# Pooling input and gates of a hybrid decoder step projected in turned form, with the merge in the layout of the output projection

### Which function is being tuned?

```python
h = rmsnorm(x, g_mix)                       # (264, 1024)
q, f, i, g, u, gate_a, gate_b = split(h @ w_in)          # 7 x 1024 columns
o = hgrn2(silu(q), 1 - f', i, log f')       # chunks of 32 for the prompt, one recurrence step for the samples
o = rmsnorm(o per head, hg_norm) * silu(g)
d = windowed_mean(u, w) - u                 # w = 2, 4, 8, 16 for the 4 groups of 256 columns; causal
y = concat(d[group] @ w_pool[group]) * pool_scale
merged = sigmoid(gate_a) * o + sigmoid(gate_b) * y
x = x + merged @ w_out
x = x + moe_top4_of_32(rmsnorm(x))          # clamped SwiGLU, 32 x 3 matrices of 1024 x 1024 (403 MB)
x = x + sigmoid(rmsnorm(x) @ w_pg) * (p @ w_pp);  y = rmsnorm(x)
# also returned: the HGRN2 states and the last 15 rows of u of every sequence
```

### What does the change do?

The four blocks g, gate_a, u, gate_b (8 chunks of `w_in`) are projected turned, as q and f are, all 264 rows in one product; their sample products go. The pooled means are formed on VectorE by shifted additions along the free axis of `uT`; the samples' older rows still go through a small product (`bo`). The last rows of `u` that are returned are turned back (`ur`). The HGRN2 output, normalised in rows, is turned by transposes (`oT`), and multiplied by the two gates and the norm's gain in turned form (`GT`). `w_pool` is now the stationary operand, so `ypT` comes out turned, and `mT` is formed on VectorE slice by slice. Gains become one value per partition. The first eight granule loads wait for the first matmul of `ypT`; the loads of the samples' state wait for the sixth q block.

```diff
-    for n in range(2):
-        chunk("g", n, n, "vv")
-    chunk("ga", 0, 0, "vv")
+    jobs += [(("gT", c), c % 4, "v") for c in range(KD)]
+    jobs += [(("gaT", c), c % 4, "a") for c in range(4)]
...
+    for n in range(4):
+        jobs += [(("dS", n // 2, n % 2, c), 4 + c, "v") for c in range(4)]
+        jobs += [(("uT", c), c % 4, "a") for c in (2 * n, 2 * n + 1)]
...
-    jobs += [(("mT", 2, 0), 1, "a"), (("mT", 0, 0), 2, "a"), (("mT", 0, 1), 3, "a")]
+    jobs += [(("gbT", c), c % 3, "a") for c in range(4)]
+    jobs += [(("ur", half), 6 + half, "a") for half in range(2)]
+    jobs += [(("bo",), 3, "v")]
+    jobs += [(("oT", t, half), 4 + 2 * t + half, "v") for t in range(2) for half in range(2)]
+    jobs += [(("gbT", c), c % 3, "a") for c in range(4, KD)]
+    jobs += [(("ypT", c), (c + 4) % 8, "v") for c in range(KD)]
...
     # SyncE
-            sp.wait_ge(s_ust, 32)
-            for n, at_ in enumerate((2, 3, 4, 5, 6, 15, 16, 17)):
-                load_first(at_, n + 1)
+            for at_ in (2, 3, 4, 5, 6, 15, 16, 17):
+                load_first(at_, 8)
...
     # GpSimd
+            wait_filled(pool, ("q", 5))
             for b in range(NS):
                 pool.dma_start(s0[:, b], state_hgrn[0, b].rearrange("h k v -> k h v")).then_inc(ld["s0"], 16)
...
     # TensorE
+            def turned_blocks(tag, kind, blocks):
+                for c in blocks:
+                    name, w = (tag, c), w_slot[chunk_no[(kind, c // 4)] % NSLOT]
+                    wait_chunk(chunk_no[(kind, c // 4)])
+                    begin(name)
+                    for k in range(KD):
+                        ins = pe.matmul(job_bank(name)[:, 0:T], w[:, k, (c % 4) * P:(c % 4 + 1) * P], hT[:, k, :],
+                                        start=(k == 0), stop=(k == KD - 1))
+                    fill_done(ins, name)
...
-            chunk("g", 0)
-            chunk("g", 1)
-            chunk("ga", 0)
+            turned_blocks("gT", "g", range(KD))
+            turned_blocks("gaT", "ga", range(4))
...
-            sample_rows("g", (6, 7, 8, 9))
-            chunk("ga", 1)
+            turned_blocks("gaT", "ga", range(4, KD))
...
-            chunk("gb", 0)
-            sample_rows("u", (10, 11, 12, 13))
-            chunk("gb", 1)
...
+            turned_blocks("gbT", "gb", range(4))
...
+                    ins = pe.transpose(job_bank(name)[0:BUF + NS, j * P:(j + 1) * P],
+                                       uT[:, 4 * half + j, 16 + SEQ - BUF:16 + T], ident)
...
+            begin(("bo",))
             for c in range(KD):
-                pe.matmul(o[:, 0:144], u[:, 0, cc], band0[g], start=True, stop=True, skip_group_check=True).then_inc(s_used, 1)
-                pe.matmul(o[:, P:SEQ], u[:, 1, cc], band1[g], start=False, stop=True, skip_group_check=True)
-                ins = pe.matmul(o[:, SEQ:T], bufrows[:, cc], selw[:, g, :], start=True, stop=True)
...
+                pe.matmul(bank[3][:, c * NS:(c + 1) * NS], bufrows[0:NS * BUF, c * P:(c + 1) * P],
+                          selw[0:NS * BUF, c // 2, :], start=True, stop=True)
+            pe.wait_ge(s_flat, 1)
...
+                    turn_half_rows("oT", o_rows, t, half)
+            turned_blocks("gbT", "gb", range(4, KD))
+            pe.wait_ge(ld["wpool"], 16)
+            pe.wait_ge(s_pooled, 1)
+            for c in range(KD):
+                name, g = ("ypT", c), c // 2
+                begin(name)
+                for k in range(2):
+                    ins = pe.matmul(job_bank(name)[:, 0:T], wpool[:, g, k, (c % 2) * P:(c % 2 + 1) * P],
+                                    dT[:, 2 * g + k, :], start=(k == 0), stop=(k == 1))
...
                     for k in range(slices):
+                        pe.wait_ge(s_merged, k + 1)
...
     # VectorE
             for n in range(2):
                 for b in range(4 * n, 4 * n + 4):
                     new_state(b)
-                gate_chunk("g", n)
+                gate_blocks(range(4 * n, 4 * n + 4))
...
+            for g, w in enumerate(WINDOWS):
+                two, src, shift = slice(2 * g, 2 * g + 2), uT[:, 2 * g:2 * g + 2], 1
+                for n in range(g + 1):
+                    lo = 2 * shift - 1
+                    step(dve.tensor_tensor(sums[n % 2][:, :, lo:272], src[:, :, lo:272], src[:, :, lo - shift:272 - shift],
+                                           ALU.add))
+                    src, shift = sums[n % 2], 2 * shift
+                dve.scalar_tensor_tensor(dT[:, two, w - 1:SEQ], src[:, :, 15 + w:272], 1.0 / w, uT[:, two, 15 + w:272],
+                                         ALU.mult, ALU.subtract)
...
+            dve.memset(stat[:, 30:31], 0.0).then_inc(s_pooled, 1)
...
+            for c in range(KD):
+                name = ("ypT", c)
+                wait_filled(dve, name)
+                wait_drained(dve, ("gbT", c))
+                drain_done(dve.scalar_tensor_tensor(gbT[:, c, :], job_bank(name)[:, 0:T], pscale[:, c:c + 1], gbT[:, c, :],
+                                                    ALU.mult, ALU.mult), name)
                 wait_drained(dve, name)
-                dve.tensor_tensor(og[lanes(t), t, :], og[lanes(t), t, :], gb[lanes(t), t, :], ALU.add)\
-                   .then_inc(s_merged, 1)
+                dve.tensor_tensor(mT[:, c, :], mT[:, c, :], gbT[:, c, :], ALU.add).then_inc(s_merged, 1)
```

More of the change, by code:

```diff
@@ L79, in bank_jobs @@
         jobs.append((("kT", n // 2, n % 2), 5 + (n + 1) % 3, "a"))
[L80 to L84, removed]
-    jobs += [(("o", t, half), 4 + 2 * t + half, "v") for t in range(2) for half in range(2)]
[L86 to L94, removed]
-    jobs += [(("mT", 2, 0), 1, "a"), (("mT", 0, 0), 2, "a"), (("mT", 0, 1), 3, "a")]
+    jobs += [(("gaT", c), c % 4, "a") for c in range(4, KD)]
+    for n in range(4):
+        jobs += [(("dS", n // 2, n % 2, c), 4 + c, "v") for c in range(4)]
+        jobs += [(("uT", c), c % 4, "a") for c in (2 * n, 2 * n + 1)]
+    jobs += [(("o", t, half), 4 + 2 * t + half, "v") for t in range(2) for half in range(2)]
+    jobs += [(("gbT", c), c % 3, "a") for c in range(4)]
[4 more added lines that the diff above has]
+    jobs += [(("ypT", c), (c + 4) % 8, "v") for c in range(KD)]
     jobs += [(("x1", 2, j), 4, "v") for j in range(4)]
-    jobs += [(("mT", 1, 0), 5, "a"), (("mT", 1, 1), 6, "a")]
     jobs += [(("x1", 0, 0), 7, "v"), (("x1", 0, 1), 0, "v")]
@@ L172, in build @@
         gfin_rows = view(OG + P, 2 * P)
+        gain_rows = view(OG + 3 * P, P)
         lbt = view(take(32), 32)
-        hgn = view(take(P), P)
+        PS = take(P)
+        pscale, hgn = view(PS, KD), view(PS + KD, 1)
         br_b = view(take(NE), NE)
@@ L207, in build @@
         v = rows3(V)
-        og = rows3(OG)
+        GT = heads(OG)
+        o_rows = rows3(R + 8192)
         tmp = [view(TMP + n * HALF, HALF) for n in range(2)]
-        u = rows3(HG)
-        gb = rows3(HG + 3072)
+        sig = [view(TMP + n * T, T) for n in range(3)]
+        uT = view(G0, KD * (T + 16)).rearrange("p (k t) -> p k t", k=KD)
+        sums = [view(BAND, 544).rearrange("p (k t) -> p k t", k=2),
+                view(G0 + KD * (T + 16), 544).rearrange("p (k t) -> p k t", k=2)]
+        share = view(BAND + 1024, 64).rearrange("p (g t) -> p g t", g=4)
+        urows = view(HG + 2048, D, BUF + NS)
+        gbT = heads(HG + 3072)
         dT = heads(HG + 6144)
@@ L215, in build @@
         bufrows = view(V, D)
-        pscale_b = view(G0, D)
-        wpool = view(G12, 2048).rearrange("p (g k n) -> p g k n", g=4, k=2)
+        wpool = view(HG, 2048).rearrange("p (g k n) -> p g k n", g=4, k=2)
         wout = view(R + 8 * GRAN, 8192).rearrange("p (k n) -> p k n", k=KD)
-        band0 = [view(BAND + g * 144, 144) for g in range(4)]
-        band1 = [view(BAND + 4 * 144 + g * P, P) for g in range(4)]
         h2 = rows3(OG)
@@ L291, in build @@
         s_sczero = sem("score_buffer_zeroed")
-        s_ogp = sem("output_gate_times_norm_gain")
+        s_gsg = sem("output_gate_sigmoid")
+        s_gaf = sem("merge_gate_applied")
+        s_flat = sem("sample_output_normalised")
         s_qm = sem("sample_queries_ready")
@@ L394, in build @@
         last_use = [("q", 3), ("q", 7), ("f", 3), ("f", 7), ("v", "s", 3), ("v", 1, 1),
-                    ("g", "s", 3), ("g", "s", 3), ("g", "s", 3), ("ga", 1, 1)]
+                    ("gT", 3), ("gT", 7), ("gaT", 3), ("gaT", 7)]
         rows_of = state_pool.rearrange("o b j d -> (o b j) d")
-        tmp_jobs = [("g", n, t) for n in range(2) for t in range(2)] + [("ga", 0, 0), ("ga", 0, 1)]
-        tmp_jobs += [("g", "s", j) for j in range(4)] + [("ga", 1, 0), ("ga", 1, 1)]
-        tmp_jobs += [("o", t, half) for t in range(2) for half in range(2)]
+        o_jobs = [("o", t, half) for t in range(2) for half in range(2)]
         def turned_bank(name, dst, copy):
@@ L589, in _ @@
                 pool.dma_start(new_hgrn_sample[0, b].rearrange("h k v -> k h v"), s0[:, b]).then_inc(s_snst, 16)
```

(218 more changed lines are left out.)

58 lines of the change are left out of this document (15 added, 43 removed).

### Where does the old version spend its time?

How to read it: one execution, slowest core, us unless ns; L and a number is a source line. 1 busy time by engine, 2 the same in 40 slices (tenths; PEclk the granted TensorE clock), 3 DMA queues, 4 the chain that set the end, 5 groups by cost and what they waited for, 6 DMA issues and landing times.

```text
span 1292.2 us, 15566 instructions
## 1 busy us (share of the span) xinstructions
PE 1224.3 (95%) x6207; PEld 553.2 (43%) x6207; DVE 332.7 (26%) x649; ACT 173.8 (13%) x431; POOL 73.4 (6%) x168
## 2 busy tenths in 40 slices
PE   7999999999999999999898999989898989899996
PEld 6855445456433343433334243433333333434244
DVE  3154344043311212212121221211121212112224
ACT  3136203121100100001010000000000100001013
POOL 8021020210000000000000000000000000000001
PEclk9999999999999999999999999999999999999998
DMA  9847282594989999999999999999999999999971
GB/s 332 294 143 244 87 291 67 204 388 174 417 356 422 421 421 421 421 422 422 422 422 422 422 422 422 422 422 422 422 422 421 421 422 422 422 421 421 421 289 36
DMA packets 80051, 461.55 MB, mean 357 GB/s; under 512 B 8181, under 2 KB 9377, under 8 KB 31112
## 3 DMA queue, kind: packets, MB, share of 16 engines
q1 hardware_dynamic: 74512, 445.18, 84.2%
q0 software_dynamic: 3424, 11.28, 2.8%
q10 hardware_dynamic: 2072, 4.49, 1.1%
HBM read 455.00 MB, written 6.39 MB: 357 GB/s over the span
## 4 chain that ended last, share of the span: by engine, by line
PE 76%; DMA 21%; DVE 2%; issue 1%; SPq 0%; ACT 0%; POOLq 0%; POOL 0%; DVEq 0%
PE bank L1159 37%; DMA arena<-in_w_down_dram 19%; PE bank L714 11%; PE bank L1214 5%; PE bank L760 4%; PE bank L1067 3%; DMA arena<-in_w_up_dram 2%; PE bank L1077 1%; PE bank L1269 1%; PE bank L737 1%; PE bank L1180 1%; PE bank L1287 1%; PE bank L938 1%; PE bank L914 1%; DVE arena L2021 1%; PE bank L1085 1%
## 5 line engine op out<-in xcount | busy, mean ns | idle before, releaser
L1159 PE MATMUL bank<-arena 128*64 128x512 f32 x3072 | 677.1, 595 | 36.9 <-DMA arena<-in_w_up_dram 25.1
L1159 PEld LDWEIGHTS bank<-arena 128*64 128x64 f32 x3072 | 221.5, 137 | 474.0 <-issue 468.8
L714 PE MATMUL bank<-arena 128*128 128x512 f32 x320 | 140.0, 595 | 0.0
L714 PEld LDWEIGHTS bank<-arena 128*128 128x128 f32 x320 | 60.0, 190 | 74.6 <-issue 73.9
L2033 DVE TENSOR_TENSOR arena<-bank,arena 128x512 f32<-128x512 f32 (+1 forms) x92 | 59.0, 682 | 73.1 <-PE bank L1214 72.8
L1214 PE MATMUL bank<-arena 128*128 128x512 f32 (+1 forms) x192 | 75.0, 602 | 0.0
L1067 PEld LDWEIGHTS bank<-arena 128*128 128x128 f32 x512 | 62.7, 196 | 25.4 <-issue 25.2
L2015 DVE TENSOR_SCALAR arena<-bank 128x512 f32<-128x512 f32 x32 | 20.6, 686 | 196.7 <-PE bank L1159 196.7
L2026 DVE COPY arena<-bank 128x512 f32<-128x512 f32 x16 | 11.1, 692 | 230.9 <-PE bank L1159 230.9
L1067 PE MATMUL bank<-arena 128*128 128x128 f32 x512 | 68.8, 288 | 0.0
L1997 DVE TENSOR_SCALAR arena<-bank 128x512 f32<-128x512 f32 x32 | 20.6, 686 | 179.9 <-PE bank L1159 179.9
(11 more groups left out here) (257 smaller groups left out, 729.8 us busy)
## 6 DMA issues: line engine op xcount, KB each, us to landing
arena<-in_w_gate_dram SPq DMA_DIRECT2D x128, 1024.0 KB, 26.5
arena<-in_w_up_dram SPq DMA_DIRECT2D x128, 1024.0 KB, 26.6
arena<-in_w_down_dram SPq DMA_DIRECT2D x126, 1024.0 KB, 26.2
arena<-in_w_in_dram SPq DMA_DIRECT2D x14, 2048.0 KB, 12.5
out_dram<-arena POOLq DMA_DIRECT2D x9, 512.0 KB, 5.4
arena<-in_state_hgrn_dram POOLq DMA_DIRECT2D x8, 512.0 KB, 13.0
arena<-sample_values ACTq DMA_DIRECT2D x8, 512.0 KB, 7.5
arena<-in_w_out_dram SPq DMA_DIRECT2D x4, 1024.0 KB, 8.3
```

The lines of the kernel that those rows point to most:

```text
L714: ins = pe.matmul(job_bank(name)[:, :], hT[:, k, toks(t)], w[:, k, :], start=(k == 0), stop=(k == KD - 1))
L1159: ins = pe.matmul(out[c][hp(one), :], src[:, k * P + CAP * one:k * P + CAP * one + CAP], w[one][:, j, halves(c)], start=(first and k == 0) ...
```

### How fast was the old version?

| | |
|---|---|
| median of 3 runs | 1295.34 us (1292.96 to 1296.7) |
| profiled execution, its own time | 1293.95 us |
| its span from first to last instruction | 1292.2 us |
| TensorE matmuls busy | 1224.3 us (95%) |
| VectorE, ScalarE, GpSimd busy | 332.7, 173.8, 73.4 us |
| HBM read | 455.00 MB, 357 GB/s over the span |
| mean granted TensorE clock | 0.997 |

### What happened to the run time?

Change in run time: -0.34%.

| | before | after |
|---|---|---|
| median of 20 runs | 1294.39 us (1292.3 to 1297.65) | 1290.3 us (1285.05 to 1296.88, without one of 6198.89) |
| ratio to before, 95% interval | | 0.9966 (0.9955 to 0.9978) |
| profiled execution, its own time | 1293.95 us | 1288.42 us |
| its span | 1292.2 us | 1286.7 us |
| TensorE matmuls busy | 1224.3 us | 1213.5 us |

By the ratio the kernel became faster by 0.34%, about 4.4 us, where 14.5 were forecast; the medians differ by 4.1 us. One execution of the 20 took 6198.89 us; it is left out of the comparison, and no run here explains it.

A forecast was written before the change was run, and what follows sets the result against it. TensorE was taken to set the pace up to the output projection, with the expert loop behind it at 422 GB/s. Savings of 11.7 + 5 - 2, about 14.5 us, gave 1281 us, range 1274 to 1289 us.

The forecast's parts named there:

- the two sample passes that go: In the turned projections: two sample passes of 7.05 us each go, against 2.4 us more for eight turned chunks.
- TensorE sets the pace up to the output projection: Before the expert loop: TensorE sets the pace, and the end should move by as much as the output projection moves.
- Turned projections: Eight chunks of g, gate_a, u, gate_b: 14.3 us each against 14.0; with two sample passes gone, 11.7 us saved.
- g's banks come round after four blocks: In the g blocks: VectorE drains the first bank at about 122 us, TensorE wants it at about 120; 2 us lost.
- The stretch from pooling to the output projection: First band product to first prompt product: 20.5 us becomes 15.5, about 5 plus 10.5 for eight output blocks; 5 us saved.
- Pooling on VectorE costs nothing: Behind the head norms: about 13 us of pooling, hidden under 33 us of gate blocks and transposes, costs nothing.
- Loads of expert weights (granules of 1 MB) that start later cost nothing: Ahead of the expert loop: granule loads start later, but places were full before the experts began, so nothing counted.

### Why the prediction missed the size

The change made the kernel faster by 4.4 us of 1294.39 (ratio 0.9966, 0.9955 to 0.9978); 1281 us was forecast, with a range of 1274 to 1289, and 1290.3 came. The direction was right, and the two sample passes that go were the main source of the gain, as forecast. The main cause of the small outcome is a new wait: TensorE stood still for 6.7 us in all before banks (the eight buffers that its products are written to) with g blocks that VectorE had not yet drained, and went on at half the clock behind the longer wait, for 1.5 us more. With the g blocks spread over eight banks in place of four used twice, and nothing else changed, the waits were gone and the kernel took 1280.84 us, ratio 0.9893 (0.9878 to 0.9907), by the ratio about 13.8 us faster than before. The forecast of 14.5 had counted 2 us of waiting that this kernel does not have, so the other terms of the sum came out nearly 3 us short.

Step by step:

- *TensorE sets the pace up to the output projection, and the end moves as much as that projection moves.* Right. The output projection's first product for the prompt rows (the first prompt product from here on) came 5.48 us sooner (270.15 to 264.67) and the span ended 5.5 us sooner; the 1022 us behind that product stayed.
- *Turned projections (blocks of weights stationary, all rows streaming past) save 11.7 us: 2.4 us more for eight chunks, 14 us less for two sample passes.* Nearly right. With g over eight banks, where no wait disturbed them, a turned product took 115.9/256 = 0.453 us, against 0.447 for q and f, so the eight chunks cost 1.5 us more than counted.
- *g's banks come round after four blocks, and VectorE drains the first only behind four sample states (the recurrence steps of four samples): 2 us lost.* This is the step that failed. It priced the first round, rightly (2.09 us), and stopped there. The second round meets the same thing: the first gate_a block takes the bank of the fifth g block, which VectorE drains behind the other four sample states. That wait was 4.59 us, and the blocks behind it cost another 1.5 us at a granted clock of 0.50. In the kernel before, gate_a's first chunk, the third in this stretch, fell on banks that had been drained by 123 us, so the late drain at 135.77 us held nobody up.
- The drain was also later than in the trace of before, at 140.50 us, and most of that the change did through the loads: with no sample pass of g to follow, a weight slot came free about 40 us sooner and a second one after it, and their loads of 2 MB ran beside the broadcasts of the sample values, which then landed in 10.3 us in place of 6.8. With those loads held back the broadcasts landed in 6.7 us, the wait ahead of gate_a was 0.81 us, and the kernel took 1284.84 us (ratio 0.992, 0.9904 to 0.9936). With those loads held back and g over eight banks it took 1281.22 us, no better than with the banks alone: the loads harm only through the banks. The Trainium skill, "DMA: Bandwidth & Descriptors", section "Issuing engines are not separate DMA queues", says that DMAs begun by different engines end on the same 16 DMA engines and interleave; the two landing times agree, though the broadcasts are issued by ScalarE and the loads by SyncE.
- *The stretch from pooling to the output projection saves 5 us, 15.5 in place of 20.5: 5 us of transposes and small products, and 10.5 of eight output blocks at the pace of VectorE's merging.* Small miss, and in part luck. From the end of the first half of gate_b's products to the first prompt product the profile shows 264.67 - 232.93 = 31.7 us, of which 14.3 are the second half, so 17.4. Its sixteen transposes took 3.61 us at the lower clock; in the run with g over eight banks they took 1.97. The 10.5 us came out as 264.67 - 253.88 = 10.8, but otherwise than reasoned: the blocks ran at TensorE's own pace, 7.2 us for all eight with no wait for the merging (0.88 us a block), and 3.6 us of the output projection's sample products came behind them.
- *Pooling on VectorE costs nothing, under the gate blocks.* Right: it ended at 238.2 us and TensorE needed it at 253.88.
- *Loads of expert weights (granules of 1 MB) that start later cost nothing.* Right, by the same 1022 us.

The sum with what was measured in the profile: 14.5 forecast, less 4.7 (waits of 6.7 where 2 were counted), 1.5 (gate_a's first blocks at the lower clock, 15.99 in place of 14.48 us), 1.5 (the pace of the products) and 1.6 (transposes, 3.61 in place of 1.97 us), and 0.5 more for an earlier start of g: 5.7 us, against 5.5 in the spans.

### What carries over to other kernels?

When a job list is cut finer, every reuse of a buffer comes sooner; so price each reuse, not only the first, by the time at which the draining engine gets to it in its own order of work, and look for idle banks before accepting the wait. Work that frees a buffer earlier also starts a transfer earlier: ask which small, urgent transfer it will then run beside. A change that moves an engine's demand ahead of another's supply can eat most of a gain that is real, and one line that widens the rotation can bring it back (here the gain rose from 0.34% to 1.07%).

### What the hardware did that was not expected

A wait cost more than itself. These rows of the kernel after give the busy time of PE, PEld, DVE, ACT and POOL, then the granted clock, DMA share and GB/s, in short stretches around the wait ahead of gate_a, and one around the sixteen transposes:

```profile
136.40:141.00 4.60, 0.08 (x1) 0.00 (x0) 4.60 (x18) 0.62 (x3) 1.77 (x2) 0.97 0.99 297
141.00:142.00 1.00, 0.93 (x2) 0.83 (x3) 0.94 (x3) 0.39 (x1) 0.83 (x1) 0.50 0.91 311
...
143.00:144.00 1.00, 1.00 (x4) 0.79 (x3) 0.00 (x0) 0.00 (x0) 0.00 (x0) 0.50 1.04 408
...
145.00:146.00 1.00, 1.00 (x7) 0.84 (x6) 0.00 (x0) 0.00 (x0) 0.00 (x0) 1.00 1.03 395
...
236.10:239.60 3.50, 3.50 (x20) 3.48 (x19) 3.35 (x13) 0.00 (x0) 1.02 (x2) 0.53 1.02 413
```

After 4.59 us without a matmul TensorE went on at half the clock, 1.2 of 2.4 GHz, until about 144 us; that added 1.5 us to the wait. The Trainium skill, "TensorE: Matmul & The Clock Gate", section "What's actually happening", has these two levels and says that activity releases the throttle; the rows at 141 to 146 us agree. The waits of 2.09 us here, and of 1.39 and 0.81 us with the loads of u held back, were followed by blocks at full pace (14.48 us each).

The clock also fell, to 0.53, in the sixteen transposes from 236.17 us, with no idle time ahead of them, only some 3 us of small transposes and eight-column products. TensorE was busy all through, so idle time does not explain it. The three experiments' profiles show the same transposes at the full clock (1.97 us each time), so this dip comes in some executions and not in others; what decides it was not tried.

The kernel after also varied more from run to run (1285.05 to 1296.88 us) than with eight banks (1278.96 to 1281.21 us in five). A run's time mostly goes with its mean granted clock: the three shortest runs of the kernel after, up to 1285.41 us, had 0.996, and the longest, 1296.88 us, had 0.990, while the five with eight banks had 0.997 or 0.998. The two other edits vary alike: 1281.59 us at 0.998 to 1287.68 at 0.993 with the loads held back, and 1278.4 at 0.998 to 1284.86 at 0.994 with both, though the profile with both shows no wait for a bank. A clock lower by 0.006 over some 1290 us is worth about 8 us, by an estimate from these numbers, of the 11.8 us between the shortest and the longest run of the kernel after. So the clock accounts for much of the spread, and waits for banks are not the only occasion on which it falls; what makes it fall in some executions is not shown.
